# The first two supertiles of phase 1 run side by side, one weight after another

**Trace summary.** The page is one execution under the profiler, slowest core; times in us unless marked ns, Lnnn a source line. Parts: engine busy times, 40 slices in busy tenths (PEclk is TensorE's granted clock), DMA queues, the critical chain, the costliest instruction groups (busy, mean ns, idle before and its releaser), DMA issues.

```text
span 1526.9 us, 29975 instructions; the slowest of 8 cores (1521.1 to 1526.9 us)
## 1 busy us (share of the span) xinstructions
PE 1457.4 (95%) x11468; PEld 1074.7 (70%) x11468; DVE 951.3 (62%) x1411; ACT 823.3 (54%) x1205; POOL 30.4 (2%) x61
## 2 busy tenths in 40 slices
PE   7669999999999999999889999999999999999997
PEld 1347777777777677777577777877778777787775
DVE  0437888898988788888624564445544446544454
ACT  1336666777777677766425544455444554444542
POOL 2000000000000000000000000000000000000000
PEclk9779999999999999999999999999999999999998
DMA  9995557666665533217962442323434244331311
GB/s 280 180 167 141 128 134 177 169 170 156 144 184 134 132 118 111 109 72 222 318 187 88 138 139 84 114 81 131 139 95 130 72 134 138 105 114 73 119 56 56
DMA packets 60733, 207.63 MB, mean 136 GB/s; under 512 B 7014, under 2 KB 9318, under 8 KB 54702
## 3 DMA queue, kind: packets, MB, share of 16 engines
q1 hardware_dynamic: 48448, 184.70, 37.0%
q0 software_dynamic: 12144, 21.01, 10.6%
HBM read 158.00 MB, written 79.18 MB: 155 GB/s over the span
## 4 chain that ended last, share of the span: by engine, by line
PE 67%; DVE 15%; DMA 6%; issue 6%; ACT 5%; another core or an unknown queue 1%; DVEq 1%; SPq 0%; ACTq 0%; POOL 0%; POOLq 0%
PE ps L671 29%; PE ps L660 14%; PE ps L535 11%; PE ps L528 5%; DMA W<-w_in 3%; DVE hT L1179 2%; DVE G L1195 2%; DMA W<-w_ada 2%; DVE T L1102 1%; DVE Cb L1129 1%; DVE Cf L1129 1%; DMA s_sb<-Sb 1%; ACT L908 1%; DVE qk L1119 1%; PE ps L803 1%
## 5 line engine op out<-in xcount | busy, mean ns | idle before, releaser
L535 PE MATMUL ps<-hT,W 128*128 128x256 bf16 x3072 | 352.5, 274 | 15.5 <-DMA W<-w_in 9.2
L535 PEld LDWEIGHTS ps<-hT,W 128*128 128x128 bf16 x3072 | 300.1, 98 | 65.6 <-issue 22.7
L528 PE MATMUL ps<-W,hT 128*128 128x512 bf16 x1024 | 235.5, 384 | 12.2 <-DMA W<-w_in 10.8
L671 PE MATMUL ps<-hT,W 128*128 128x256 bf16 x2048 | 230.8, 274 | 2.2 <-DVE wsT L1324 1.7
L671 PEld LDWEIGHTS ps<-hT,W 128*128 128x128 bf16 x2048 | 199.5, 98 | 31.6 <-issue 8.1
L1377 DVE SCALAR_TENSOR_TENSOR qk<-qk,ps 128x1024 f32<-128x1024 f32 x32 | 39.1, 1222 | 249.5 <-PE ps L671 249.5
L528 PEld LDWEIGHTS ps<-W,hT 128*128 128x128 bf16 x1024 | 99.2, 99 | 127.0 <-issue 23.1
L660 PE MATMUL ps<-W,hT 128*128 128x512 bf16 x512 | 117.4, 383 | 0.8 <-DVE al4b L1278 0.8
L660 PE MATMUL ps<-W,vb 128*128 128x512 bf16 x512 | 117.7, 379 | 0.0
L671 PE MATMUL ps<-Cf,W 128*128 128x256 bf16 x1024 | 114.4, 273 | 0.0
L671 PEld LDWEIGHTS ps<-Cf,W 128*128 128x128 bf16 x1024 | 100.2, 98 | 11.6
(11 more groups left out here) (171 smaller groups left out, 2243.1 us busy)
## 6 DMA issues: line engine op xcount, KB each, us to landing
xt<-x SPq DMA_DIRECT2D x32, 512.0 KB, 5.9
s_qk<-qk SPq DMA_DIRECT2D x16, 1024.0 KB, 5.4
xt<-s_qk SPq DMA_DIRECT2D x16, 1024.0 KB, 6.7
W<-s_wst SPq DMA_DIRECT2D x6, 2048.0 KB, 15.4
W<-w_ada SPq DMA_DIRECT2D x8, 1024.0 KB, 17.4
W<-w_in POOLq DMA_DIRECT2D x4, 2048.0 KB, 51.9
s_hts<-hT SPq DMA_DIRECT2D x16, 512.0 KB, 3.3
s_v<-vb SPq DMA_DIRECT2D x16, 512.0 KB, 2.7
```

Of the source, the lines that this page charges most:

```text
L528: ins = e.matmul(P[pr][:, H[n]], lhsT=h[:, kc, k * 128:(k + 1) * 128], rhs=W[:, kc, H[n]], start=(kc == 0), stop=(kc == 7))
L535: ins = e.matmul(P[pr][:, m * ST:(m + 1) * ST], lhsT=W[:, kc, c0 + m * 128:c0 + (m + 1) * 128], rhs=h[:, kc, :], start=(kc == 0), stop=(kc ...
L671: ins = e.matmul(P[pr][:, m * ST:(m + 1) * ST], lhsT=W[:, kc, c0 + m * 128:c0 + (m + 1) * 128], rhs=h[:, kc, :], start=(kc == 0), stop=(kc ...
```

**Old kernel.**

| | before |
|---|---|
| time, fastest of the runs | 1529.7 us |
| the profiled execution's own time | 1528.46 us |
| its span, slowest core | 1526.9 us |
| TensorE busy | 1457.4 us (95%) |
| VectorE busy | 951.3 us (62%) |
| ScalarE busy | 823.3 us (54%) |
| granted clock, 40 slices | `9779999999999999999999999999999999999998` |
| DMA, mean busy share, 40 slices | `9995557666665533217962442323434244331311` |
| TensorE busy, 40 slices | `7669999999999999999889999999999999999997` |

**Computes.**

```python
def _layer(x, c, norm_g, w_ada, b_ada, w_in, ...):           # x (16, 2048, 1024), w_in (1024, 8224)
    mod = jax.nn.silu(c) @ w_ada + b_ada
    shift, scale, gate = jnp.split(mod, 3, axis=-1)
    h = _rmsnorm(x, norm_g) * (1.0 + scale[:, None, :]) + shift[:, None, :]
    p = h @ w_in
    (q, k, v, z_gla, ra_f, ra_b, u, vs, z_gmlp, m_gla, m_gmlp) = _split_cols(p, IN_SPLITS)
    log_a_f = jnp.maximum(jax.nn.log_sigmoid(ra_f @ alpha_fw_w + alpha_fw_b) / GLA_TAU, LOG_DECAY_FLOOR)
    log_a_b = ...                                            # the same, backward
    o_fw = _gla_chunked(qh, kh, vh, laf, strict=False)       # chunks of 64, a state per head
    o_bw = flip(_gla_chunked(flip(qh), flip(kh), flip(vh), flip(lab), strict=True))
    o = o_fw + o_bw                                          # then normed by head
    y_gla = (o * jax.nn.silu(z_gla)) @ w_br_gla
    u = jax.nn.gelu(u, approximate=False)
    vs = _layernorm(jax.nn.gelu(vs, approximate=False), gmlp_ln_g, gmlp_ln_b)
    sg = jnp.einsum('gts,bnsgc->bntgc', gmlp_ws, vs) + gmlp_bs.T[None, None, :, :, None]
    y_gmlp = (u * sg * jax.nn.silu(z_gmlp)) @ w_br_gmlp
    merged = jax.nn.sigmoid(m_gla) * y_gla + jax.nn.sigmoid(m_gmlp) * y_gmlp
    return x + gate[:, None, :] * (merged @ w_out)           # a final RMSNorm follows
```

**Change tried.** Phase 1 begins with a block for supertiles 0 and 1 together. The weights are loaded in the order q, k, v, vs, u, z_gmlp, and both supertiles use a weight before the next one is needed (k of supertile 1 comes after vs). w_ada is staged in the buffers of z_gmlp, u, vs and the spare one, so q, k and v wait for no staging. The rows of supertile 2 and the stores of h and v of the first supertiles are issued after the u weight has landed, the store of q and k of supertile 0 after the v weight. Supertile 1 has its gelu(u) and its normed vs in the spare buffer, and the gate and fold work that uses that buffer begins one supertile later, as do GpSimd's cast copies of the phase 2 weights. From supertile 2 on the loop is as before.

```diff
...
         stage = flat(Wst).bitcast(F32).rearrange("p (k n) -> p k n", n=D)
         gchunk, grow = stage[:, 0, :], stage[0:2, 0, :]
+
+        gu1 = stage[:, 1:3, :]
+        vsn1 = flat(Wst)[:, 6 * D:8 * D].rearrange("p (k n) -> p k n", k=2)
...
-        wa = [flat(w).bitcast(F32)[:, k * 2 * D:(k + 1) * 2 * D] for w in (Wv, Wzm, Wqk, Wst) for k in range(2)]
+        wa = [flat(w).bitcast(F32)[:, k * 2 * D:(k + 1) * 2 * D] for w in (Wzm, Wu, Wvs, Wst) for k in range(2)]
...
-        GATE_S = 2
-        FOLD_S = 4
+        GATE_S = 3
+        FOLD_S = 5
...
+            def qk_store(q):
+                e.wait_ge(d_kf, q + 1)
+                e.dma_start(out=qks[st1(q)[1]], in_=flat(qk)).then_inc(st_qk, 16)
+
+            def pr_store(q):
+                e.wait_ge(d_sg, 2 * q + 2)
+                e.dma_start(out=prs[st1(q)[1]], in_=flat(prodT)).then_inc(st_pr, 16)
+
+            def v_store(s):
+                e.wait_ge(a_v, 2 * s + 2)
+                e.dma_start(out=vsc[st1(s)[1]], in_=flat(vb[s % 2])).then_inc(st_v[s % 2], 16)
+
             e.wait_ge(d_xn, 1)
             x_load(1)
+            e.wait_ge(ld_wv, 16)
+            qk_store(0)
+            e.wait_ge(ld_wu, 16)
+            e.wait_ge(d_xn, 2)
+            x_load(2)
             ht_store(0)
-            for s in range(NST + 1):
+            ht_store(1)
+            v_store(0)
+            sb_store(0, 1)
+            v_store(1)
+            e.wait_ge(d_xn, 3)
+            x_load(3)
+            pr_store(0)
+            ht_store(2)
+            for s in range(2, NST + 1):
                 q = s - 1
...
-            for w, c0, s in ((Wvs, C_VS, ld_wvs), (Wu, C_U, ld_wu), (Wv, C_V, ld_wv), (Wzm, C_ZM, ld_wzm),
-                             (Wqk, C_Q, ld_wqk)):
-                if w is Wv:
-                    e.wait_ge(wa_mm, 2)
-                if w is Wzm:
-                    e.wait_ge(wa_mm, 4)
-                if w is Wqk:
-                    e.wait_ge(wa_mm, 6)
-                    for n in range(2):
-                        e.dma_start(out=w[:, :, H[n]], in_=w_in_v[:, :, c0 + n * 512:c0 + (n + 1) * 512]
-                                    ).then_inc((s, ld_wk)[n], 16)
-                else:
-                    e.dma_start(out=w[:], in_=w_in_v[:, :, c0:c0 + 1024]).then_inc(s, 16)
+            for n, s in enumerate((ld_wqk, ld_wk)):
+                e.dma_start(out=Wqk[:, :, H[n]], in_=w_in_v[:, :, C_Q + n * 512:C_Q + (n + 1) * 512]).then_inc(s, 16)
+            e.dma_start(out=Wv[:], in_=w_in_v[:, :, C_V:C_V + 1024]).then_inc(ld_wv, 16)
+            e.wait_ge(wa_mm, 6)
+            e.dma_start(out=Wvs[:], in_=w_in_v[:, :, C_VS:C_VS + 1024]).then_inc(ld_wvs, 16)
+            e.wait_ge(wa_mm, 4)
+            e.dma_start(out=Wu[:], in_=w_in_v[:, :, C_U:C_U + 1024]).then_inc(ld_wu, 16)
+            e.wait_ge(wa_mm, 2)
+            e.dma_start(out=Wzm[:], in_=w_in_v[:, :, C_ZM:C_ZM + 1024]).then_inc(ld_wzm, 16)
...
+            def ra(h):
+                for kc in range(8):
+                    ins = e.matmul(P[a][0:96, 0:ST], lhsT=Wra[:, kc, :], rhs=h[:, kc, :],
+                                   start=(kc == 0), stop=(kc == 7))
...
             e.wait_ge(ld_id, 16)
-            trans_h(0)
+            h0, h1 = hT
+            trans_h(0, d)
             pe_mod(e)
-            for s in range(NST):
+            e.wait_ge(m_wra, 3)
+            e.wait_ge(d_h, 1)
+            ra(h0)
+            e.wait_ge(d_ra, 1)
+            e.wait_ge(m_alpha, 4)
+            z(d, 0).then_inc(p_zf, 1)
+            z(a, 1).then_inc(p_zb, 1)
+            trans_h(1, b)
+            pe_rowsum(e)
+            e.wait_ge(ld_wqk, 16)
+            e.wait_ge(a_ex, 1)
+            fm(d, Wqk, h0, 0).then_inc(p_q, 1)
+            e.wait_ge(a_ex, 2)
+            e.wait_ge(d_h, 2)
+            ra(h1)
+            e.wait_ge(ld_wk, 16)
+            fm(b, Wqk, h0, 512).then_inc(p_k, 1)
+            e.wait_ge(d_q, 1)
+            e.wait_ge(d_ra, 2)
+            z(d, 0).then_inc(p_zf, 1)
+            z(a, 1).then_inc(p_zb, 1)
+            e.wait_ge(a_ex, 3)
+            fm(d, Wqk, h1, 0).then_inc(p_q, 1)
+            e.wait_ge(b_bb, 8)
+            pe_kt(e, 0)
+            e.wait_ge(ld_wv, 16)
+            e.wait_ge(a_kt, 1)
+            tm(c, Wv, h0, 0).then_inc(p_v, 1)
+            e.wait_ge(a_ex, 4)
+            tm(a, Wv, h0, 1).then_inc(p_v, 1)
+            e.wait_ge(a_v, 1)
+            tm(c, Wv, h1, 0).then_inc(p_v, 1)
+            e.wait_ge(a_v, 2)
+            e.wait_ge(d_kf, 1)
+            pe_kv(e, 0, 1, b)
+            tm(a, Wv, h1, 1).then_inc(p_v, 1)
+            e.wait_ge(d_T, 1)
+            pe_kv(e, 0, 0, b)
+            e.wait_ge(ld_wvs, 16)
+            e.wait_ge(a_v, 3)
+            tm(c, Wvs, h0, 0).then_inc(p_vs, 1)
+            e.wait_ge(d_T, 2)
+            tm(b, Wvs, h0, 1).then_inc(p_vs, 1)
+            e.wait_ge(a_vs, 1)
+            tm(c, Wvs, h1, 0).then_inc(p_vs, 1)
+            e.wait_ge(a_vs, 2)
+            tm(b, Wvs, h1, 1).then_inc(p_vs, 1)
+            e.wait_ge(a_vs, 3)
+            fm(c, Wqk, h1, 512).then_inc(p_k, 1)
+            e.wait_ge(ld_wu, 16)
+            e.wait_ge(d_q, 2)
+            fm(d, Wu, h0, 0).then_inc(p_u, 1)
+            e.wait_ge(a_v, 4)
+            fm(a, Wu, h0, 512).then_inc(p_u, 1)
+            e.wait_ge(a_u, 1)
+            fm(d, Wu, h1, 0).then_inc(p_u, 1)
+            e.wait_ge(a_u, 2)
+            fm(a, Wu, h1, 512).then_inc(p_u, 1)
+            e.wait_ge(ld_wzm, 16)
+            e.wait_ge(a_vs, 4)
+            fm(b, Wzm, h0, 0).then_inc(p_zm, 1)
+            e.wait_ge(a_u, 3)
+            trans_h(2, d)
+            e.wait_ge(a_u, 4)
+            fm(a, Wzm, h0, 512).then_inc(p_zm, 1)
+            e.wait_ge(a_zm, 1)
+            e.wait_ge(d_vsn, 2)
+            e.wait_ge(b_wsb, 1)
+            sg(b, 0)
+            e.wait_ge(d_kf, 2)
+            sg(c, 1)
+            e.wait_ge(d_sp, 1)
+            fm(b, Wzm, h1, 0).then_inc(p_zm, 1)
+            e.wait_ge(a_zm, 2)
+            fm(a, Wzm, h1, 512).then_inc(p_zm, 1)
+            e.wait_ge(a_zm, 3)
+            e.wait_ge(d_vsn, 4)
+            sg(b, 0, vsn1)
+            e.wait_ge(d_sp, 2)
+            sg(c, 1, vsn1)
...
+            def logs(s, dn):
+                e.wait_ge((p_zf, p_zb)[dn], s + 1)
+                e.activation(out=L[dn][:, :, 1:65], in_=P[(d, a)[dn]][:, :].rearrange("p (m t) -> p m t", t=64),
+                             func=AF.Exp, scale=-1.0).then_inc(a_ex, 1)
+                e.wait_ge(a_ex, 2 * s + dn + 1)
+                e.activation(out=L[dn][:, :, 1:65], in_=L[dn][:, :, 1:65], func=AF.Ln, bias=1.0).then_inc(a_ln, 1)
+
+            def lr(s):
+                e.wait_ge(d_bn, 2 * s + 2)
+                if s >= 1:
+                    e.wait_ge(d_vsn, 2 * s)
+                own_a.mark(e.activation(out=mv[:, :, 1], in_=mv[:, :, 1], func=AF.Ln, bias=EPS))
+                e.wait_ge(own_a.sem, own_a.n)
+                e.activation(out=mv[:, :, 1], in_=mv[:, :, 1], func=AF.Exp, scale=-0.5).then_inc(a_lr, 1)
+
+            def eg(s):
+                g = st1(s)[1]
+                e.activation(out=egf[:, g, :], in_=tot[0][:], func=AF.Exp)
...
+            def gelu_vs(s, k, pr):
                 e.wait_ge(p_vs, 2 * s + k + 1)
-                if s >= 1:
+                if s >= 2:
                     e.wait_ge(d_sg, 2 * (s - 1) + k + 1)
-                e.activation(out=G[k][:], in_=P[b][:, :], func=AF.Gelu).then_inc(a_vs, 1)
+                elif s == 1:
+                    e.wait_ge(d_vsn, k + 1)
...
             def gelu_u(s, n):
                 e.wait_ge(p_u, 2 * s + n + 1)
-                if s >= 1:
+                if s >= 2:
                     e.wait_ge(d_sg, 2 * (s - 1) + n + 1)
-                e.activation(out=gu[:, n, :], in_=P[(d, a)[n]][:, :], func=AF.Gelu).then_inc(a_u, 1)
+                elif s == 1:
+                    e.wait_ge(wa_mm, 8)
...
             sumsq(0)
             rstd(0)
+            sumsq(1)
+            rstd(1)
+            logs(0, 0)
+            logs(0, 1)
+            decays(0, 0)
+            decays(0, 1)
+            eg(0)
             e.wait_ge(b_in, 80)
             e.activation(out=flat(wsT), in_=T[:], func=AF.Copy).then_inc(b_wsb, 1)
-            for s in range(NST):
+            e.wait_ge(d_q, 1)
+            logs(1, 0)
+            logs(1, 1)
+            act_kt(e, 0)
+            v_evac(0, 0)
+            v_evac(0, 1)
+            v_evac(1, 0)
+            act_state(e, 0, 1)
+            v_evac(1, 1)
+            decays(1, 0)
+            decays(1, 1)
+            eg(1)
+            sumsq(2)
+            rstd(2)
+            e.activation(out=warm[0:1, 0:1], in_=zero[0:1, 0:1], func=AF.Gelu)
+            gelu_vs(0, 0, c)
+            gelu_vs(0, 1, b)
+            lr(0)
+            gelu_vs(1, 0, c)
+            gelu_vs(1, 1, b)
+            gelu_u(0, 0)
+            gelu_u(0, 1)
+            lr(1)
+            gelu_u(1, 0)
+            gelu_u(1, 1)
+            e.wait_ge(d_vsn, 4)
```

(309 more changed lines are left out.)

52 lines of the change are left out of this document (20 added, 32 removed).

**Estimate beforehand.** TensorE was taken to bound the kernel except at its start, where weight loads do. Supertile 1's vs at about 116 us plus 38.5 and about 6 opened supertile 2 near 160, 6 us sooner; forecast 1520 us, range 1508 to 1531.

**Outcome.** Slower: a run takes 0.84% more time than it did.

The kernel takes 1540.17 to 1545.69 us against 1529.7 to 1530.22 us before: a ratio of 1.0084, 95% interval 1.0061 to 1.0107. The kernel is about 13 us slower, where 10 us faster was forecast.

The account below looks back on a forecast made before the run.

Parts of the forecast that it names:

- The start is bound by the weight loads, and what follows only shifts: Kernel start: weight loads bound TensorE only there; later code is the same, so time moves with supertile 2's opening, 166.93 us.
- Two supertiles of work for each weight fill the gaps: TensorE's waits for weights in the first block: 18 us of idling and several more of slow matmuls could go.
- The rows wait for u, and the first gelu waits for the rows: Supertile 2's rows issue after u lands; ScalarE squares them before the first gelu of vs; supertile 1's vs starts about 116 us.
- u lands at 102 to 106 us: Fourth weight load, now u: forecast to land at 102 to 106 us, as the fourth landed before.
- 8 to 12 us for the rows, about 4 for squares, scale and first gelu: Between u's landing and supertile 1's vs: 8 to 12 us loading supertile 2's rows, about 4 for ScalarE and scaling.
- 38.5 us of products and about 6 behind the restart: From supertile 1's vs to supertile 2: products at 3.5 us each, 38.5 us; transposes, spatial products and gating waits, about 6.
- The strongest way to the other side: First block: TensorE idles before the gelu, its clock falls, a serial chain delays v; supertile 2 opens near 175 us, kernel 1537 us.
- The sum: Opening of supertile 2: u's landing, rows, squares and gelu, then products and waits, giving near 160 us, 6 us sooner.

**Why the prediction was wrong.**

The main cause of the 13 us is an order of work that couples ScalarE to a held transfer: the squares of supertile 2's rows stand ahead of the first gelu of vs, and those rows are issued only after the u weight has landed. TensorE idled 17 to 23 us by core for that gelu (18.56 on the slowest), with the vs weight in place. Putting the squares, and the scaling that needs them, behind the gelus, and changing nothing else, took the kernel's time from 1.0084 of the time before to 0.9946 (interval 0.9921 to 0.9971), some 21 us; issuing the rows at once instead took it to 0.9971 (0.991 to 1.0032). The prediction had this chain, and took it to cost less than the change gains, above all because it put the landing of u too early.

Point by point:

- *The start is bound by the weight loads, and what follows only shifts.* Right. Counted from the opening of supertile 2 the rest took 1354 to 1359 us by core after and 1353 to 1360 before; the loss is made ahead of it.
- *Two supertiles of work for each weight fill the gaps.* Right. With the squares behind the gelus, supertile 2 opened at 152 to 160 us by core, against 165 to 171 before, and the kernel was 0.3 to 0.8% faster than the one before. The side by side block itself gains.
- *The rows wait for u, and the first gelu waits for the rows.* The mechanism was right, and the trace shows just this chain: u landed at 124.9 us, the second half of the rows was there at 135.4, the gelu began at 138.6, TensorE resumed at 139.7.
- *u lands at 102 to 106 us, as the fourth weight did before, with about as many bytes ahead of it.* This is the step that failed: the landing of u was the term that was mis-sized. u landed at 109 to 125 us by core, 124.9 on the slowest: 21 us more than the middle of the forecast. Bytes were counted and packets were not. The q and k weight is loaded as two column halves, and these now come first; all of q and k was there at 64 to 77 us by core, where one transfer of the same bytes was there at 58 to 64. With that one transfer u landed at 107 to 114 us, the slowest 114 and not 125, and the time was 1.0047 of the time before (1.0024 to 1.0071). In two other runs with the halves the slowest u came at 121 us, so the halves account for 7 to 11 of the 21 us. Before, the fourth weight ended TensorE's wait at 103 to 110 us by core; that core 1's 106.39 stood for all is another part of the error, some 4 us. No run shows what the rest comes from.
- *8 to 12 us for the rows, about 4 for squares, scale and first gelu.* A little short: 10.5 us to the square of the second half and 4.3 from there to TensorE's restart on the slowest core, 14.8 in all where the sum has 12; by core 14 to 18.
- *38.5 us of products and about 6 behind the restart.* 46.2 us measured (139.69 to 185.87, and the same on every core), 2 us more than the 44. It is not the clock, though the clock was low: it was granted at 0.50, the 1.2 GHz level, between 130 and 140 us, when TensorE was busy for 0.31 us of 10, and the two vs products after the wait took 9.17 us. With the rows issued at once the same two products took 7.07 us, and TensorE then idled 2.55 us for a gelu, so that k began 9.62 us after vs in both. The 2 us are ScalarE's: after the first two gelus of vs (138.55 us) it waits for and takes part in the norm of supertile 0's vs, and is back at the gelus at 148.14; the first of these frees the accumulator that k needs.
- *The strongest way to the other side: idle before the gelu, a lower clock, and a serial chain that puts v late; 1537 us.* The first two came, though the low clock cost nothing, as just said, and the size was nearer than the forecast's (1540 to 1546 us measured). The third did not: on the slowest core the v products waited 3.29 us for their weight, not for the chain.

The sum, restated for the slowest core: u 21 us late, the rows, squares and gelu 3 late, the products 2 late; 160 becomes 186. On all cores supertile 2 opened 61 to 64 us behind the landing of u, where the sum has 56. So had u landed at 104 us as forecast, supertile 2 would have opened at 165 to 168 us (an estimate from these numbers), hardly sooner than before (165 to 171). By this estimate most of the forecast gain was missing from the terms behind u, and the late u turned that into a loss.

What stays open: how much of the spread between the cores after the change (17 us between their spans, against 6 before) comes from the halves alone. With one transfer it was 9 us in one execution.

**What to carry to other kernels.**

When a transfer is held back to clear the way for another, follow its data to every engine: an instruction that waits for it blocks all that stands behind it in that engine's order, needed or not. Date the landing of a load by the shape of its runs and the slowest core, not by the bytes ahead of it on one core. Where a load comes first its split counts; where it comes last it may not: before, with q and k last, TensorE waited at most 1.65 us for their halves on any core.

**What the runs showed of the hardware.**

- Packets of half the width used the queue worse than expected: between 33 and 60 us at 67.1% and 68.6% of the engines' time, the queue carried 1.97 MB in 1846 packets with the halves (rows of 512 values, 1 KB each as written) and 2.72 MB in 1345 packets with the whole weight (2 KB each), both on core 4. Over all cores it was 1.94 to 2.17 MB with the halves and 2.58 to 2.94 MB with the whole weight. The Trainium skill, page "DMA: Bandwidth & Descriptors", section "Specifications", gives 512 bytes as the least transfer for line rate. These rows do not agree for a load that converts float32 to bf16 beside other traffic: written runs of 1 KB, twice that size, moved 28% fewer bytes than runs of 2 KB.
- Stores on SyncE's queue slow the weights on GpSimd's queue, on some cores far more than on others: with the stores of h, v, q and k issued at once as well as the rows, v landed at 82 us on core 1 and at 103 us on core 3; with the rows alone issued at once, at 83 and 86 us.
- The lower clock of TensorE cost nothing where ScalarE set the pace: two vs products took 9.17 us after the wait of 18.56 us (granted clock 0.50, the 1.2 GHz level, from 130 us to their start and 0.78 on average until the next product) and 7.07 us after a wait of 2.15 us, with the rows issued at once (granted clock 0.97 from 114 to 124 us), and in both the next product began 9.62 us after the start of the first, when ScalarE's gelu was done.
